# A hybrid mixer and memory kernel: recurrence fronts first, memory products in three single-pass terms, a merged tail

### What does this kernel compute?

```python
h = rms_norm(x, norm_mix)                       # x (1024, 1024)
p = h @ w_in                                    # 4096 columns and more, four groups
y_a = rwkv7_mixer(...)                          # delta-rule recurrence, 4 heads of 64
y_b = conformer_conv_mixer(...)                 # causal depthwise conv, width 31
y_c = hgrn2_mixer(...)                          # gated linear recurrence
y_d = stick_breaking_mixer(...)                 # strictly causal attention
x = x + concatenate([y_a, y_b, y_c, y_d]) @ w_out
hx, mn = rms_norm(x, norm_xattn), rms_norm(mem, norm_mem)     # mem (256, 1024)
q, k, v = hx @ wq, mn @ wk, mn @ wv             # 4 heads of 256
x = x + (softmax(q k^T / 16) v) @ wo
return rms_norm(x, norm_final)
```

### Which lines change?

The front of pair 1's recurrence is placed before the recurrence of pair 0 proper, with buffers of its own (`ra`, `rkk`, `DC`, the bonus) and a buffer `A` of 22 rows that takes in `B`. The memory arrives transposed from the host and is normalised and split into `mem_hi` and `mem_lo`; each of the 16 loose tiles of `wk` and `wv` is split by GpSimd (`mws`) into the rings of `whi` and `wlo`, and the products are three fp32r terms of 256 moving columns. `S_AT` shares a buffer with `S_V`, and the stages of stick-breaking attention follow each other strictly. The tail stages are a chain of their own (`z`) among the pieces. `TILE_ORDER`, `MERGE`, the opening and the order of the loads (`LOADS`) are new; `wo` is loaded right behind `wq`.

```diff
-OPENING = "x0 a0 x1 a1 x2 a2 x3 b0 b1 b2 b3 a3 b4 c0 a4 a5 c1 c2 a6 x4 x5 x6 x7 S c3 c4 a7 c5 b5 c6 c7 b6 b7"
+OPENING = "x0 x1 a0 a1 x2 a2 b0 x3 b1 b2 x4 b3 a3 c0 a4 x5 x6 a5 c1 c2 c3 x7 b4 b5 S c4 b6 a6 c5 c6 c7 b7 a7"
...
-    ('rw', 1, 'k'), ('rw', 0, 'r'), ('s', 0, 'v'), ('s', 0, 'q'), ('rw', 1, 'v'), ('rw', 1, 'r'), ('cv', 0, 'glu'), ('s', 0, 'gate'), ('s', 1, 'v'),
-    ('s', 1, 'k'), ('rw', 0, 'gate'), ('s', 1, 'gate'), ('cv', 1, 'glu'), ('s', 1, 'q'), ('cv', 1, 'val'), ('cv', 0, 'val'), ('h', 0, 'gate'),
-    ('h', 0, 'q'), ('h', 1, 'q'), ('h', 0, 'f'), ('h', 1, 'i'), ('h', 0, 'i'), ('h', 1, 'f'), ('h', 1, 'gate'), ('cv', 0, 'gate'), ('cv', 1, 'gate'),
-    ('rw', 1, 'gate'), ('mk', 0), ('mk', 2), ('mk', 3), ('mk', 4), ('mk', 6), ('mk', 5), ('mk', 7), ('mv', 0), ('mv', 1), ('mv', 2), ('mv', 3), ('mv', 4),
-    ('mv', 5), ('mv', 6), ('mk', 1), ('mv', 7),
+    ('s', 0, 'q'), ('rw', 0, 'r'), ('rw', 0, 'v'), ('rw', 1, 'r'), ('rw', 1, 'gate'), ('s', 0, 'v'), ('rw', 1, 'v'), ('cv', 0, 'glu'), ('s', 0, 'gate'),
+    ('cv', 0, 'gate'), ('cv', 1, 'glu'), ('cv', 1, 'gate'), ('rw', 0, 'gate'), ('s', 1, 'gate'), ('s', 1, 'v'), ('s', 1, 'k'), ('s', 1, 'q'),
+    ('cv', 1, 'val'), ('cv', 0, 'val'), ('h', 0, 'gate'), ('h', 1, 'q'), ('h', 0, 'q'), ('h', 0, 'f'), ('h', 0, 'i'), ('h', 1, 'gate'), ('h', 1, 'f'),
+    ('h', 1, 'i'), ('mk', 0), ('mk', 4), ('mk', 3), ('mk', 1), ('mk', 7), ('mk', 2), ('mk', 5), ('mv', 0), ('mk', 6), ('mv', 1), ('mv', 2), ('mv', 3),
...
-FIRST_TILES = (("rw", 0, "k"), ("rw", 0, "v"), ("s", 0, "k"))
+FIRST_TILES = (("rw", 0, "k"), ("rw", 1, "k"), ("s", 0, "k"))
...
-    'a p13 a p11 a2 p13 a p5 a p6 a s p a2 s p a p9 a p a p s p3 s p4 a p7 s a p8 s p a s p3 a2 p s p2 a p a p a p a2 '
...
-    'p c2 p5 c p c p4 c p2 h p c p c2 b p7 h p3 c p5 c h p4 h p c h p12 c p c3 p2 h p3 h p h p h p10 c2 p3 h p c p6 h '
-    'p4 c p2 h p c p2 c p4 h p9 c p c2 h p12 h p5 c2 h p3 c p2 h c2 p4 h p5 h p4 c p9 b h c p17 ')
+    'p5 a p15 a2 p a p9 a p a p5 a p16 a p4 a2 p9 a p a p s a p4 a s p5 a2 p a p3 s p4 s2 p5 a p3 a p3 a p9 s a p6 a '
...
+    'p3 g p2 g p4 g p2 g2 p4 g p g p c p c g p2 g c g4 b2 m2 w b g2 m b2 m3 b g m2 g b g m c b2 g w c w b h2 p2 h p6 '
+    'w p4 c p c p5 b p4 w p2 h p b p6 h w p c b p h p h2 b p b p4 c h p w p2 b p5 h w h p w h p b p4 h b p2 c h p c '
+    'b2 p6 h p5 h p2 h p3 w h2 c p3 c p3 h p h c p w h2 c w p15 w p z w p4 w p12 z w p4 z p2 z p z p z2 p3 z p z3 p4 '
+    'z6 ')
+
+LOADS = "S L3 S L S2 L S2 L9 S2 L5 S M2 L2 O3 L7 O L3 X L3 E"
...
+def raw_needs(kind, part=0):
+
+    users = [(t, p) for t in TILE_ORDER if unsplit(t) for p in weight_parts(t)]
+    n = users.index((kind, part)) - LOOSE_SLOTS
+    if n < 0:
+        return []
+    before, p = users[n]
+    return [("mws",) + before + (p,) if of_memory(before) else ("proj",) + before + (0,)]
...
         step(rec, ("rwb", i))
-        halves(rec, ("tok", "v", i), lambda h: [proj("rw", i, "v")])
+    for i in range(2):
+        before = [("rfin", 0)] if i else []
+        halves(rec, ("tok", "v", i), lambda h: [proj("rw", i, "v")] + before)
         step(rec, ("bon", i))
-        halves(rec, ("tok", "b", i), lambda h: [("rwb", i)])
-        halves(rec, ("tok", "k", i), lambda h: [("rwb", i)])
-        step(rec, ("low", i))
+        halves(rec, ("tok", "b", i), lambda h: [("rwb", 1)] + before)
+        halves(rec, ("tok", "k", i), lambda h: [("rwb", 1)] + before)
+        step(rec, ("low", i), ("rwb", 1))
...
+        for u in range(len(sb_units())):
+            for stage in ("sbz", "sbt", "sbv"):
+                step(stick, (stage, i, u))
         step(stick, ("sbo", i), proj("s", i, "gate"))
...
-    full = [proj(*t) for t in TILE_ORDER if not unsplit(t)]
-    mem = [(("mn", 0), full), (("mn", 1), full), (("mT", 0), [("mn", 0)]), (("mT", 1), [("mn", 1)])]
+    mem = []
+    step(mem, ("msq",), *[proj(*t) for t in TILE_ORDER if not unsplit(t)])
+    step(mem, ("msum",))
+    step(mem, ("mrs",))
+    for q in range(2):
+        step(mem, ("mnorm", q))
+    step(mem, ("mhi", 0))
+    for q in range(2):
+        step(mem, ("mlo", q))
+        if q == 0:
+            step(mem, ("mhi", 1))
+
+    users = [(t, p) for t in TILE_ORDER if of_memory(t) for p in weight_parts(t)]
+    split = []
+    for n, (t, p) in enumerate(users):
+        slot = [proj(*users[n - SPLIT_SLOTS][0])] if n >= SPLIT_SLOTS else [("msq",)]
+        step(split, ("mws",) + t + (p,), *slot, *raw_needs(t, p))
+
+    tail = []
+    step(tail, ("mix", 0), ("rfin", 0), ("rfin", 1), ("cfin",), ("hfin", 0), ("hfin", 1), ("sbo", 1))
+    for stage in (("mix", 1), ("hT",), ("x2n",), ("query", 0), ("query", 1)):
+        step(tail, stage)
...
-    first, second = cut(rec, ("lora", 1, 0))
+    first, second = cut(rec, ("tok", "v", 1, 0))
...
-    s += [("mix", n) for n in range(2)] + [("hT",), ("x2n",), ("query", 0), ("score", 0), ("query", 1), ("pT", 0), ("score", 1)]
-    s += [("value", 0), ("pT", 1), ("value", 1), ("final", 0), ("final", 1), ("fin",)]
...
-        rS, rC, ra, rkk, rVt, rBt, rKt, rTT, rP1 = 1, 2, 3, 5, 8, 9, 10, 11, 12
+        rS, rC, rVt, rBt, rKt, rTT, rP1 = 1, 2, 8, 9, 10, 11, 12
+        ra, rkk = (3, 21), (5, 0)
...
-            for t in split_kinds[-SPLIT_SLOTS:]:
-                tile_done(pool, t)
-            for i in range(2):
-                pool.dma_start(mem_rows[i], mem[i * P:(i + 1) * P, :]).then_inc(sem(f"mem_loaded{i}"), 16)
+            pool.wait_ge(sem("mem_sq"), 1)
+            gain = c0("mg", 0, KT).unsqueeze(2).broadcast_to([P, KT, M])
+            done(pool, nc.gpsimd.tensor_tensor(mem_raw, mem_raw, gain, ALU.mult), "mem_gained")
+
+            def mlo(q):
+                half = slice(q * KT // 2, (q + 1) * KT // 2)
+                pool.wait_ge(sem("mem_hi"), q + 1)
+                done(pool, nc.gpsimd.tensor_tensor(mem_lo[:, half, :], mem_raw[:, half, :], mem_hi[:, half, :].bitcast(F32), ALU.subtract), "mem_lo")
+
+            def mws(*a):
+                kind, part = tuple(a[:-1]), a[-1]
+                e, raw_ = split_slot(kind, part), loose[:, raw_slot(kind, part)]
+                loose_ready(pool, kind, part)
+                slot_free(pool, kind, part)
+                done(pool, nc.gpsimd.tensor_scalar(whi[:, e], raw_, 1.0, 1.0, ALU.mult, ALU.mult), "mw_hi")
+                done(pool, nc.gpsimd.tensor_tensor(wlo[:, e], raw_, whi[:, e].bitcast(F32), ALU.subtract), "mw_split")
+
+            run({"mlo": mlo, "mws": mws})
...
+            def mrs():
+                pe.wait_ge(sem("mem_sum"), 1)
+                bank = rw.pe_open(pe, ("mrs",))
+                rw.pe_post(mm(bank[:, 0:M], negone, mem_sum, start=True, stop=True), ("mrs",))
+
+            def mem_piece(kind, h, k):
+
+                key = kind + (h,)
+                if k == 0:
+                    pj.pe_open(pe, key)
+                    pe.wait_ge(sem("mem_lo"), 2)
+                    pe.wait_ge(sem("mw_split"), mem_parts.index((kind, weight_parts(kind)[-1])) + 1)
+                bank, of = pj.bank(key), split_slot(kind)
+                if kind[0] == "mk":
+                    a, b, out = (whi[:, of, k, :], wlo[:, of, k, :]), (mem_hi[:, k, :], mem_lo[:, k, :]), bank[:, 0:M]
+                else:
+                    m, other = slice(k // KT * P, (k // KT + 1) * P), split_slot(kind, 1)
+                    pair = slice(of, None, other - of) if other < of else slice(of, other + 1, other - of)
+                    a = mem_hi[:, k % KT, m], mem_lo[:, k % KT, m]
+                    b = whi[:, pair, k % KT, :], wlo[:, pair, k % KT, :]
+                    out = bank[:, k // KT * M:(k // KT + 1) * M].rearrange("p (e n) -> p e n", n=P)
+                mm(out, a[0], b[0], start=k % KT == 0, stop=False)
+                mm(out, a[0], b[1], start=False, stop=False)
+                ins = mm(out, a[1], b[0], start=False, stop=k % KT == KT - 1)
+                if k == piece_list(kind)[-1][1]:
...
+            def msq():
+                act.wait_ge(sem("mem_loaded"), 32)
+                done(act, av(mem_sq, mem_raw, ACT.Square), "mem_sq")
+
+            def mrs():
+                act.wait_ge(sem("mem_sum"), 1)
+                copy_out(rw, ("mrs",), mem_rs, func=ACT.Ln, scale=-1.0 / D, bias=eps_ap(RMS_EPS))
+                exp(mem_rs, mem_rs, scale=-0.5, name="mem_rs")
+
+            def mhi(q):
+                half = slice(q * KT // 2, (q + 1) * KT // 2)
+                act.wait_ge(sem("mem_normed"), q + 1)
+                done(act, nc.scalar.copy(mem_hi[:, half, :], mem_raw[:, half, :]), "mem_hi")
...
-                    act.wait_ge(sem("rw_done"), p)
+                    act.wait_ge(sem("bars_ready"), p)
...
+            def msum():
+                dve.wait_ge(sem("mem_sq"), 1)
+                ok(V.tensor_reduce(mem_sum, mem_sq.rearrange("p k m -> p m k"), AX.X, ADD), "mem_sum")
+
+            def mnorm(q):
+                half = slice(q * KT // 2, (q + 1) * KT // 2)
+                dve.wait_ge(sem("mem_gained"), 1)
```

(152 more changed lines are left out.)

271 lines of the change are left out of this document (127 added, 144 removed), and 9 rows, old and new, of the table MERGE.

### What did one profiled run look like?

How to read it: one execution, slowest core, us unless ns; L and a number is a source line. 1 busy time by engine, 2 the same in 40 slices (tenths; PEclk the granted TensorE clock), 3 DMA queues, 4 the chain that set the end, 5 groups by cost and what they waited for, 6 DMA issues and landing times.

```text
span 479.7 us, 11120 instructions; the slowest of 8 cores (474.5 to 479.7 us)
## 1 busy us (share of the span) xinstructions
PE 430.0 (90%) x4680; PEld 337.8 (70%) x4680; DVE 253.3 (53%) x492; ACT 185.0 (39%) x340; POOL 62.2 (13%) x57
## 2 busy tenths in 40 slices
PE   1999999998999979947799999986899999999984
PEld 0484877887777757836687878864778899848941
DVE  2992979797534441678653234666546653220212
ACT  3652213848531302793741115155446223303212
POOL 3860474313003021000002100010000000000000
PEclk9999999999999995985999999995599999998999
DMA  7793123204101002420130000073647444694001
GB/s 199 186 255 117 44 81 96 89 0 133 46 5 37 13 1 81 145 82 2 46 89 1 3 1 3 4 223 134 221 129 235 127 127 128 208 318 175 1 0 44
DMA packets 13009, 45.95 MB, mean 96 GB/s; under 512 B 1568, under 2 KB 1696, under 8 KB 11424
## 3 DMA queue, kind: packets, MB, share of 16 engines
q1 hardware_dynamic: 12672, 44.20, 30.3%
q0 software_dynamic: 288, 1.05, 0.6%
HBM read 44.72 MB, written 0.52 MB: 94 GB/s over the span
## 4 chain that ended last, share of the span: by engine, by line
PE 79%; DVE 9%; ACT 7%; issue 3%; DMA 2%; POOL 1%; SPq 0%; DVEq 0%; ACTq 0%
PE bank L844 11%; PE bank L821 10%; PE bank L823 8%; PE bank L822 8%; PE bank L841 6%; PE units L856 5%; PE bank L1261 3%; PE bank L1170 3%; PE bank L1204 3%; PE bank L856 2%; ACT B L1291 2%; ACT A L1291 2%; DVE A L1575 2%; DVE B L1917 2%; PE units L791 2%
## 5 line engine op out<-in xcount | busy, mean ns | idle before, releaser
L821 PE MATMUL bank<-act_hi,whi 128*128 128x512 f32 x168 | 72.8, 433 | 1.6 <-POOL wlo L762 1.6
L823 PE MATMUL bank<-act_hi,wlo 128*128 128x512 f32 x168 | 66.8, 398 | 0.0
L822 PE MATMUL bank<-act_lo,whi 128*128 128x512 f32 x168 | 66.6, 397 | 0.0
L844 PE MATMUL bank<-h_own,loose 128*128 128x128 f32 (+1 forms) x288 | 50.8, 322 | 0.0
L761 POOL TENSOR_SCALAR whi<-wraw 128x512 fp32r<-128x512 f32 x24 | 22.4, 935 | 201.7 <-PE bank L823 186.4
L844 PEld LDWEIGHTS bank<-h_own,loose 128*128 128x128 f32 x288 | 43.5, 217 | 5.1 <-issue 2.8
L856 PEld LDWEIGHTS units<-A 64*64 64x64 f32 x1504 | 37.0, 135 | 9.6 <-issue 5.4
L856 PE MATMUL units<-A 64*64 64x64 f32 x1504 | 41.4, 221 | 2.2 <-ACT A L1424 1.4
L821 PEld LDWEIGHTS bank<-act_hi,whi 128*128 128x128 f32 x168 | 31.9, 190 | 14.7 <-issue 7.4
L762 POOL TENSOR_TENSOR wlo<-wraw,whi 128x512 fp32r<-128x512 f32 x24 | 37.1, 1546 | 2.0
L823 PEld LDWEIGHTS bank<-act_hi,wlo 128*128 128x128 f32 x168 | 31.9, 190 | 7.5
(11 more groups left out here) (286 smaller groups left out, 669.4 us busy)
## 6 DMA issues: line engine op xcount, KB each, us to landing
loose<-in_w_tiles SPq DMA_DIRECT2D x34, 512.0 KB, 4.0
wraw<-in_w_tiles SPq DMA_DIRECT2D x24, 256.0 KB, 2.9
A<-in_x SPq DMA_DIRECT2D x8, 512.0 KB, 6.0
w_out_sb<-in_w_out SPq DMA_DIRECT2D x4, 1024.0 KB, 7.7
wq_sb<-in_wq SPq DMA_DIRECT2D x4, 1024.0 KB, 11.7
wo_sb<-in_wo SPq DMA_DIRECT2D x4, 1024.0 KB, 20.9
rows<-in_mem POOLq DMA_DIRECT2D x1, 512.0 KB, 5.2
hxT<-in_mem POOLq DMA_DIRECT2D x1, 512.0 KB, 5.7
```

The costliest lines, as they stand in the source:

```text
L821: mm(bank, wh, act_hi[:, k, cols], start=k == 0, stop=False)
L822: mm(bank, wh, act_lo[:, k, cols], start=False, stop=False)
L823: ins = mm(bank, wl, act_hi[:, k, cols], start=False, stop=k == KT - 1)
L844: ins = mm(bank[:, 0:dst_cols(act)], w, act, start=k == 0, stop=k == KT - 1)
```

### What were the times without the change?

| what | value |
|---|---|
| time, median of 3 runs | 484.92 us (483.07 to 503.92) |
| the profiled execution's own time | 481.45 us |
| span of its slowest core | 479.7 us |
| TensorE busy (PE) | 430.0 us, 90% of the span |
| VectorE (DVE), ScalarE (ACT), GpSimd (POOL) busy | 253.3, 185.0, 62.2 us |
| chain that ended last | PE 79%, DVE 9%, ACT 7% |
| granted TensorE clock, mean of the eight cores | 0.942 to 0.955 |
| HBM read | 44.72 MB |

### What was expected?

TensorE was taken to bound the kernel (busy 430.0 of 479.7 us): 484.9 - 16 (products, transposes) - 13 (fronts) - 5 (memory preparation) - 4 (tail) + 4 (new waits) = 451 us, range 432 to 471.

### Faster or slower?

The kernel now needs 4.1% more time.

The changed kernel took 502.91 us (median of 4 runs, 502.35 to 504.99) against 485.28 us, a ratio of 1.041 (95% interval 1.037 to 1.045): slower, where 451 us had been forecast.

The account below looks back on a forecast made before the run.

Parts of the forecast that it names:

- The new waits: GpSimd's splits of 16 memory tiles (79 us against 43 us of TensorE work) and VectorE's added load: 4 us given back.
- The way in which the forecast was to fail: GpSimd, starting after the last full projection, starves TensorE for 36 us and the clock falls: 487 us; slower by over 2%: 0.06.
- The memory products: 384 fp32r instructions of 256 columns take 43 us instead of 57.4: 14 us saved, plus some 2 us of transposes.
- The front of pair 1's recurrence, placed earlier: At 200 to 220 us, hidden among split projections: 10 us of idle time and 3 us of clock saved.
- The preparation of the memory rows: With the gap at 320 to 340 us; the new chain is no shorter, so only 5 us back.
- The tail: Last 20 us, 6.5 us idle: memory pieces between the early tail stages hide some waits before that, 4 us saved.

### Why was the prediction wrong?

The changed kernel took 502.91 us against 485.28 (1.041), where 451 us had been forecast. The main cause of the slowdown: GpSimd's instructions that read on-chip memory hold back VectorE instructions with two inputs there, until GpSimd ends. Splitting each of the 16 memory weight tiles on GpSimd (1.08 + 2.44 us) put such instructions into the very stretch in which VectorE's 0.23 and 0.35 us steps of the gated recurrence and the convolution decide when TensorE may go on. With each split replaced by fills (GpSimd writes a constant and reads nothing) of nearly the same length, 2.9 instead of 3.5 us, and nothing else changed, the kernel took 475.16 us instead of 502.91: 27.7 us, or some 27 by the ratios to the kernel before (1.041 and 0.984). The same two kinds of reading instruction added to the kernel before, as work that nothing waits for, took it from 482.75 to 500.73 us (one run without a lowered clock); fills added there left it at 483.15, where the kernel before took 484.18. VectorE's instructions show it from their side: what those after 320 us took beyond the shortest of the same form adds up to 27.8 us in the changed kernel, 0.4 us in the kernel before and 2.6 us with fills (that the first is so near the 27.7 us is chance: not all of it is on TensorE's way, and the low clock adds to the loss).

Where the 27.7 us lie is seen by cutting the time after 320 us by the stretches' rows (busy time of TensorE times granted clock, busy time lost to a low clock, idle time; in us, from slices of 20 us of the slowest core, so to about 1 us):

| after 320 us | before | changed | changed, fills |
|---|---|---|---|
| work at full clock | 131.7 | 122.5 | 121.3 |
| lost to the low clock | 10.6 | 19.3 | 10.6 |
| idle | 17.4 | 38.9 | 21.4 |
| sum | 159.7 | 180.7 | 153.3 |

The change did take work from TensorE (9 us), and lost 21.5 us to idle time and 8.7 us to a clock that fell with it. With fills most of both is back: 17.5 us of idle time and 8.7 us of clock.

Point by point:

- The new waits: "I give back 4 us", against 38 us of gains. This is the step that failed. It priced GpSimd as a supplier of split tiles and VectorE by its own load, and had no term for one stopping the other. Measured: 27.7 us. The trace of the kernel before already shows the hold: in its opening, where GpSimd splits the projection weights with the same kinds of instruction, VectorE's seven additions of 1,024 columns take from 1,224 to 2,202 ns.
- The way in which the forecast was to fail: GpSimd "starves TensorE", 487 us. The side was right, the way wrong. A tile took 3.5 us on GpSimd, not the 5.0 us got by doubling the times of half tiles (0.94 and 1.55 us); GpSimd waited 44.8 us for TensorE, and TensorE waited for VectorE. The size was 16 us too small.
- The memory products: 110 to 115 ns for an fp32r instruction of 256 columns, 43 us in all instead of 57, and 2 us for transposes that go. At full clock the changed kernel starts one every 0.12 us (412.05, 412.17, 412.29 us), at the low clock every 0.21 us. Summed from start to start, the products took 57 us before, 49 us with fills, and 55 us in the changed kernel, where about a quarter of them passed at the low clock's pace. The mechanism was right; of the 14 us some 8 were there with fills, and 2 in the changed kernel.
- The front of pair 1's recurrence, placed earlier: "I count 10 us for the idle time and 3 for the clock". Between 120 and 220 us TensorE was busy for 86.6 us at clock 0.91 before and 90.0 us at 1.00 after. Between 220 and 320 us it fell from 94.9 to 90.6 us. By 320 us the changed kernel had done 281 us of full-clock work (busy time times clock, slice by slice) against 278: 3 us, not 13. The gain was made and mostly given back by 320 us; no run undid the fronts alone, so how much of that is theirs is not shown.
- The preparation of the memory rows: 5 us expected back, none came. Even with fills TensorE is idle for 12.5 of the 40 us after 320 (before: 7.5), with the clock at 0.57 to 0.75. It does 18 us of full-clock work in them, against 24 before: 6 us lost. There a VectorE reduction of 3.7 us and, beside it, GpSimd's gain multiply of 3.6 us lie on the way to the first product. Whether they cost these 6 us was not tested.
- The tail (output projection to final norm, now with memory products among its stages): 4 us expected. TensorE is idle for 10 us in the last 60 of the kernel before and for some 6 us in the last 60 with fills: about as forecast.

So with the hold taken away the change is worth 7.6 us (0.984), not 34. In the spans of the slowest cores it is 6.4 us, and the same cut divides them: TensorE is 2 us ahead by 320 us (13 forecast), falls back 6 us in the next 40 (5 gained in the forecast), has 8 us less full-clock work in all (16 forecast) and gains 2 us behind 360 us (4 forecast). These are readings of stretches, not tests of the single parts.

The Trainium skill's page SBUF — State Buffer, section Who interferes with whom, says that VectorE and GpSimd contend for one pair of ports held for a whole instruction: a VectorE instruction with two SBUF inputs contends with a GpSimd one that reads SBUF, not with one that only writes. The traces agree for these instructions: 2.40 instead of 0.23 us beside a reading subtraction, 350 to 353 ns for the 60 multiplies of the convolution with 48 fills added, and 0.28 us, as ever, for steps one of whose two inputs comes from PSUM. Beyond that, the traces show VectorE's TENSOR_SCALAR, with a single tensor in SBUF, held as well: 2.33 instead of 0.29 us beside a reading subtraction, and 1.16 instead of 0.35 us beside a fill.

### What carries over to other kernels?

Before work is moved to GpSimd, look at what VectorE does in that stretch: if its short instructions with two on-chip inputs (or TENSOR_SCALAR with one) stand between TensorE's, each reading GpSimd instruction of 2.4 us can cost its full length there, although no semaphore joins the two. The sign in a profile is one form whose longest time is many times its median and equals a GpSimd instruction that overlaps it; the test is to replace GpSimd's instructions by fills of the same length, which leave two-input instructions alone. A stretch of chains with little cover is the wrong place for such work. Where TensorE has long products queued it can cost little: in the opening of the kernel before (20 to 40 us) TensorE was busy for all 20 us beside VectorE additions stretched to up to 2.2 us. Moving the split of the memory weights there was not tried.

### What did the runs show of the hardware that was not expected?

- For VectorE instructions with two inputs in SBUF the hold depends on whether GpSimd reads and not on how long it works: 46.5 us of fills added to the kernel before left its time the same (0.999), about as much time in reading instructions cost 18 us (one run).
- VectorE's TENSOR_SCALAR with one tensor in SBUF is held by fills too: 1,156 instead of 346 ns for 128 columns, 1.40 instead of 0.75 us for 1,024.
- It works both ways: in the changed kernel GpSimd's subtraction of 1,024 columns took 2.34 us at its shortest and up to 3.22 us where VectorE was streaming 1,024 columns. A VectorE scan of 128 columns took 2.48 us beside it and 0.42 us where nothing held it.
- Idle time came with a lower clock: in the 120 us after 320 us TensorE's busy time fell by 23 us and the mean granted clock from 0.89 to 0.79, so that what it still did also took longer; with fills the clock was 0.89 again.
- A granted clock of 0.81 appears in stretches in which TensorE hardly idles. With the split moved to ScalarE and VectorE (525.02 us) it was 0.81 on all eight cores between 480 and 500 us, with TensorE busy for 20.00 of 20 us. In the kernel before with reading instructions added, four cores had 0.81 between 400 and 440 us and the other four, running the same program, 1.00. So a time that contains it says less about the edit than it seems to; what sets it off was not tested.
